# Value quarters of the cached attention: one per quarter in up to four slots, and a new home for the small parameter loads

### Which function is being tuned?

```python
past_k = cache_k[l][page_table].reshape(dec_b, past_len, ATT_HEADS, 2, HEAD_DIM)
past_v = cache_v[l][page_table].reshape(dec_b, past_len, ATT_HEADS, V_DIM)
...
p = jax.nn.softmax(jnp.concatenate(scores, axis=-1), axis=-1)
w = p[:, :, 0] - lam * p[:, :, 1]
outs.append(jnp.einsum('bhqk,bkhe->bqhe', w[..., off:off + n].astype(v.dtype), v, ...))
...
z_re = jnp.einsum('btgh,gph->btgp', uf, bb_re)      # bb from ssm_b_re, ssm_b_im
y = (jnp.einsum('btgp,ghp->btgh', x_re, c_re.astype(f32))
     - jnp.einsum('btgp,ghp->btgh', x_im, c_im.astype(f32)) + d_skip.astype(f32) * uf)
...
x = x + merged @ lp['w_out']                        # then the mixture of experts
```

### What does the change do?

- `value_slot`: value quarters 0 to 21 go by turns to slots 10 and 11, as before; quarters 22 to 31 go by turns to slots 10, 11, 6 and 7. Slots 6 and 7 held the last column block of `w_gate`.
- TensorE multiplies value quarters one per step: those of batch i - 1 in steps (i, 2), (i, 3), (i + 1, 0) and (i + 1, 1), where two stood in (i, 2) and two in (i, 3). In the last batch they stand as before. VectorE's `batch_out` moves from q = 0 to q = 1.
- `w_out1` and `w_out2`, which use slots 6 and 7, are loaded after the last value quarter was used.
- ScalarE issues nine small parameter arrays right after the constants, where it issued them, and six scan blocks with them, after the norm and the arrival of `w_in01`. The six scan blocks (`ssm_b`, `ssm_c`) are issued by SyncE between `w_in` and the first keys, with a semaphore of their own.

```diff
--- before.py
+++ after.py
@@ -60,7 +60,7 @@
 NEG = -1e30
 NSLOT = 12
 GROUP = 4
-N_SMALL = 15
+N_SMALL = 9
 
 
 CONST_COLS = {}
@@ -132,7 +132,7 @@
 for _name, _s in LOADS:
     _loads[_s] += 16
     SLOT[_name], LOADED[_name] = _s, _loads[_s]
-KSLOT, VSLOT = 8, 10
+KSLOT = 8
 
 
 FIRST = 9
@@ -164,6 +164,16 @@
         out[name] = at
         at += n
     return out
+
+
+def value_slot(v):
+
+    return 10 + v % 2 if v < 22 else (10, 11, 6, 7)[v % 4]
+
+
+def value_load(v):
+
+    return sum(value_slot(u) == value_slot(v) for u in range(v + 1))
 
 
 
@@ -333,10 +343,11 @@
         pages = sb("pages", [1, NB * NPG], I32)
 
         loaded = [sem(f"loaded{s}") for s in range(NSLOT)]
-        s_k, s_v = [sem(f"keys_loaded{s}") for s in range(2)], [sem(f"values_loaded{s}") for s in range(2)]
+        s_k = [sem(f"keys_loaded{s}") for s in range(2)]
+        s_v = {s: sem(f"values_loaded{s}") for s in (10, 11, 6, 7)}
         s_vec = sem("vectors_in")
         s_const, s_x, s_par, s_pages = sem("consts_in"), sem("x_in"), sem("params_in"), sem("pages_in")
-        s_subg = sem("head_gain_in")
+        s_subg, s_bc = sem("head_gain_in"), sem("scan_blocks_in")
         s_late, s_xagain, s_bias, s_gfin = sem("late_params_in"), sem("x_again_in"), sem("biases_in"), sem("final_gain_in")
         s_kvout, s_out = sem("kv_written"), sem("outputs_written")
         act_full, act_done = sem("act_bank_full"), sem("act_bank_emptied")
@@ -423,6 +434,12 @@
             sp.dma_start(pages[:, :], A["page_table"].rearrange("a b -> (a b)").unsqueeze(0)).then_inc(s_pages, 16)
             for c in range(4):
                 load_block("w_in", A["w_in"][0], c)
+            for i, name in enumerate(["ssm_b_re", "ssm_b_im"]):
+                sp.dma_start(bin_[:, i], A[name][0].rearrange("(j a) p h -> (a p) j h", a=2)).then_inc(s_bc, 16)
+            for i, name in enumerate(["ssm_c_re", "ssm_c_im"]):
+                for a in range(2):
+                    sp.dma_start(cdup[:, i, :, a * 64:(a + 1) * 64], A[name][0].rearrange("(c g) h p -> (g h) c p", c=NCT)
+                                 ).then_inc(s_bc, 16)
             sp.wait_ge(s_pages, 16)
 
             w_gate, w_bs, w_ba, w_out = A["w_gate"][0], A["w_branch_ssm"][0], A["w_branch_attn"][0], A["w_out"][0]
@@ -451,11 +468,11 @@
                 if idx == 25:
                     load("w_ba1", w_ba[256:512, :], 2)
                     load("w_out0", w_out[0:256, :], 2)
-                if idx == 26:
-                    load("w_out1", w_out[256:512, :], 2)
-                    load("w_out2", w_out[512:768, :], 2)
             sp.wait_ge(k_turned, NB * NPG)
             load("w_out3", w_out[768:1024, :], 2)
+            sp.wait_ge(v_used, NB * 4)
+            load("w_out1", w_out[256:512, :], 2)
+            load("w_out2", w_out[512:768, :], 2)
 
             def load_chunk(n, e, k):
 
@@ -522,19 +539,14 @@
                 (logdt[:, 0:2], A["ssm_log_dt"][0].rearrange("(j a) -> j a", a=2)),
                 (x0rows[:, 0, :], A["state_ssm_re"][0].rearrange("b (j a) p -> (b j) (a p)", a=2)),
                 (x0rows[:, 1, :], A["state_ssm_im"][0].rearrange("b (j a) p -> (b j) (a p)", a=2)),
-                (bin_[:, 0], A["ssm_b_re"][0].rearrange("(j a) p h -> (a p) j h", a=2)),
-                (bin_[:, 1], A["ssm_b_im"][0].rearrange("(j a) p h -> (a p) j h", a=2)),
             ]
-            for i, name in enumerate(["ssm_c_re", "ssm_c_im"]):
-                src = A[name][0].rearrange("(c g) h p -> (g h) c p", c=NCT)
-                for a in range(2):
-                    small.append((cdup[:, i, :, a * 64:(a + 1) * 64], src))
             for i, name in enumerate(["lambda_q1", "lambda_k1", "lambda_q2", "lambda_k2"]):
                 small.append((lamv[:, i, :], A[name][0].partition_broadcast(P)))
             for dst, src in small[:4]:
                 act.dma_start(dst, src).then_inc(s_vec, 16)
             act.dma_start(cst[:, :], A["consts"]).then_inc(s_const, 16)
-            assert len(small) == N_SMALL + 4
+            for dst, src in small[4:]:
+                act.dma_start(dst, src).then_inc(s_par, 16)
 
 
             act.wait_ge(s_x, 48)
@@ -548,9 +560,6 @@
             for t, (t0, n) in enumerate(TILES):
                 rms(t, n, normj, s_ssq)
 
-            wait_loaded(act, "w_in01")
-            for dst, src in small[4:]:
-                act.dma_start(dst, src).then_inc(s_par, 16)
             act.dma_start(subg, A["attn_subln_g"][0].partition_broadcast(P)).then_inc(s_subg, 16)
 
             def job(i):
@@ -786,9 +795,12 @@
             wait_loaded(pool, "w_in31")
             pool.wait_ge(s_pages, 16)
             for idx in range(4 * NB):
-                if idx >= 2:
-                    pool.wait_ge(v_used, idx - 1)
-                page_quarter(pool, cv, idx // 4, idx % 4, VSLOT + idx % 2, s_v[idx % 2])
+                earlier = [u for u in range(idx) if value_slot(u) == value_slot(idx)]
+                if earlier:
+                    pool.wait_ge(v_used, earlier[-1] + 1)
+                elif idx >= 2:
+                    pool.wait_ge(act_full, ACT_JOB["gate"] + 16)
+                page_quarter(pool, cv, idx // 4, idx % 4, value_slot(idx), s_v[value_slot(idx)])
                 if idx == 12:
                     pool.wait_ge(ps, 6)
                     pool.dma_start(ydram[NE * CAP:, :].rearrange("(p a) (c n) -> p (a c) n", p=64, n=256),
@@ -930,10 +942,11 @@
 
                 if s == 0:
                     pe.wait_ge(s_eTc, i + 1)
-                pe.wait_ge(s_v[s % 2], 64 * ((4 * i + s) // 2 + 1))
+                at_v = value_slot(4 * i + s)
+                pe.wait_ge(s_v[at_v], 64 * value_load(4 * i + s))
                 for j in range(4):
                     last = mm(psum[32 * j:32 * j + 32, 3, :], eT[:, s, 32 * j:32 * j + 32],
-                              ring[:, VSLOT + s % 2, j * 512:(j + 1) * 512], s == 0, s == 3 and j > 0)
+                              ring[:, at_v, j * 512:(j + 1) * 512], s == 0, s == 3 and j > 0)
                 last.then_inc(v_used, 1)
                 if s == 3:
                     mm(psum[0:32, 3, :], EnT, vt[0:NSMP, 2, :], False, True).then_inc(s_pvd, 1)
@@ -1045,16 +1058,23 @@
                     keys_turn(i, 2)
                     if i:
                         values(i - 1, 0)
+                    if i == NB - 1:
                         values(i - 1, 1)
                     scores(i, 1)
                 else:
+                    if q == 1 and i >= 2:
+                        values(i - 2, 3)
                     keys_turn(i, q)
                     if q == 0 and i:
                         scores(i - 1, 3)
+                    if q == 0 and i >= 2:
+                        values(i - 2, 2)
                     if q == 3:
-                        if i:
+                        if i == NB - 1:
                             values(i - 1, 2)
                             values(i - 1, 3)
+                        elif i:
+                            values(i - 1, 1)
                         scores(i, 2)
                     if GATE_AT <= idx < GATE_AT + 16:
                         gate(idx - GATE_AT)
@@ -1091,6 +1111,7 @@
                             last = tr(b[:, ct * P:(ct + 1) * P], bpad[:, c, ct, :])
                         last.then_inc(dve_full, 1)
                 if idx == 4:
+                    pe.wait_ge(s_bc, 96)
                     for c in range(2):
                         b = dbank()
                         for ct in range(NCT):
@@ -1532,7 +1553,7 @@
 
             for idx in range(4 * NB):
                 i, q = divmod(idx, 4)
-                if q == 0 and i >= 2:
+                if q == 1 and i >= 2:
                     batch_out(i - 2)
                 if idx == 0:
                     heads_in(2, "qks")
@@ -1561,6 +1582,7 @@
                     CP(x0T[:, :, :, :].rearrange("p c b j -> p c (b j)"),
                        job("x0")[:, 0:256].rearrange("p (c r) -> p c r", c=2)).then_inc(dve_done, 1)
                     fre, fim = bc(prmT[:, 2, :], 2, [P, NJ, GH]), bc(prmT[:, 3, :], 2, [P, NJ, GH])
+                    v.wait_ge(s_bc, 96)
                     for c, (ta, tb, op) in enumerate([(0, 1, ALU.subtract), (1, 0, ALU.add)]):
                         TT(t16a, bin_[:, ta], fre, ALU.mult)
                         step(TT(t16b, bin_[:, tb], fim, ALU.mult))
```

### Where does the old version spend its time?

One profiled execution on the slowest core, in us unless ns is written; L12 is line 12 of the kernel. 1 busy time (PEld: TensorE's weight loads), 2 busy tenths in 40 slices (PEclk: granted clock), 3 DMA queues, 4 the chain that ended last, 5 costly groups with the idle time before them and its releaser, 6 DMA issues.

```text
span 1736.4 us, 18598 instructions
## 1 busy us (share of the span) xinstructions
PE 1460.1 (84%) x6951; PEld 621.3 (36%) x6951; DVE 395.2 (23%) x932; ACT 302.7 (17%) x540; POOL 122.0 (7%) x217
## 2 busy tenths in 40 slices
PE   1897887966784979999999999999999999988890
PEld 1455444633452544333332332323323233222230
DVE  1324656642322251111101010010110101001004
ACT  1115445534421010000000000000000000000001
POOL 1000112011111000000000000000000000000003
PEclk7999888977886976999999999999999999999975
DMA  9345445759545232999999999999999999999954
GB/s 337 118 155 171 148 167 169 206 193 339 181 159 192 81 118 107 397 419 417 418 419 417 419 416 418 418 417 419 416 418 418 418 418 416 419 417 418 417 208 142
DMA packets 130760, 536.45 MB, mean 309 GB/s; under 512 B 20657, under 2 KB 21394, under 8 KB 96882
## 3 DMA queue, kind: packets, MB, share of 16 engines
q1 hardware_dynamic: 103842, 476.22, 68.8%
q0 software_dynamic: 15920, 51.66, 9.2%
q10 hardware_dynamic: 10912, 7.42, 1.5%
HBM read 519.37 MB, written 15.88 MB: 308 GB/s over the span
## 4 chain that ended last, share of the span: by engine, by line
PE 47%; DMA 37%; DVE 4%; issue 4%; ACT 3%; ACTq 2%; POOLq 2%; POOL 1%; SPq 0%; DVEq 0%
PE psum L844 44%; DMA ring<-in_w_gate_up 32%; PE psum L847 3%; DMA ring<-in_cache_v 3%; ACTq L553 2%; POOLq L406 1%; DMA ring<-in_w_down 1%; ACT arena L597 1%; DMA ring<-in_w_in 1%; DVE arena L1831 1%; POOL ring L407 1%; DMA ring<-expert_rows,rowi 0%; ACT L603 0%; ACT L588 0%; POOLq L407 0%
## 5 line engine op out<-in xcount | busy, mean ns | idle before, releaser
L844 PE MATMUL psum<-ring,arena 128*64 128x512 f32 (+2 forms) x3664 | 864.0, 616 | 121.7 <-DMA ring<-in_cache_v 60.7
L844 PEld LDWEIGHTS psum<-ring,arena 128*64 128x64 f32 (+2 forms) x3664 | 247.8, 138 | 673.5 <-issue 420.5
L844 PE MATMUL psum<-arena 128*32 128x128 f32 (+10 forms) x1982 | 356.8, 386 | 17.5 <-DVEq L1485 6.1
L844 PEld LDWEIGHTS psum<-arena 128*32 128x32 f32 (+3 forms) x1982 | 179.4, 158 | 209.0 <-issue 180.9
L1782 DVE TENSOR_SCALAR arena<-psum 128x256 f32<-128x256 f32 x66 | 24.9, 420 | 699.5 <-PE psum L844 699.5
L844 PE MATMUL psum<-arena,ring 128*128 128x288 f32 x480 | 141.6, 455 | 35.5 <-ACT arena L563 23.8
L844 PEld LDWEIGHTS psum<-arena,ring 128*128 128x128 f32 x480 | 101.1, 216 | 69.3 <-ACT arena L563 25.1
L802 POOL DMA_DIRECT2D expert_rows<-arena x66 | 34.9, 533 | 1112.9 <-ACT arena L740 1080.6
L407 POOL DMA_DIRECT2D ring<-in_cache_v x128 | 69.0, 539 | 472.6 <-PE psum L844 327.4
L597 ACT ACTIVATE arena<-psum 128x512 f32<-128x512 f32 x128 | 69.8, 595 | 148.0 <-PE psum L847 147.7
L847 PE MATMUL psum<-cst,arena 128*128 128x128 f32 (+2 forms) x291 | 50.7, 304 | 46.3 <-DMA cst<-in_consts 10.3
(11 more groups left out here) (219 smaller groups left out, 523.2 us busy)
## 6 DMA issues: line engine op xcount, KB each, us to landing
ring<-in_w_gate_up SPq DMA_DIRECT2D x264, 1024.0 KB, 21.0
ring<-in_w_down SPq DMA_DIRECT2D x132, 1024.0 KB, 26.2
ring<-in_cache_k SPq DMA_DIRECT2D x128, 256.0 KB, 4.0
ring<-in_cache_v POOLq DMA_DIRECT2D x128, 256.0 KB, 4.2
expert_rows<-arena POOLq DMA_DIRECT2D x66, 128.0 KB, 5.9
ring<-in_w_in SPq DMA_DIRECT2D x8, 1024.0 KB, 15.1
ring<-in_w_gate SPq DMA_DIRECT2D x8, 1024.0 KB, 6.9
expert_rows<-arena POOLq DMA_DIRECT2D x1, 4608.0 KB, 29.2
```

Source lines behind the costliest of these rows:

```text
L844: return nc.tensor.matmul(out, lhsT=a, rhs=b, start=start, stop=stop, skip_group_check=True)
```

### What were the times without the change?

| | us |
|---|---|
| median of 3 runs | 1738.63 (1738.15 to 1744.87) |
| the profiled execution | 1738.23 |
| its span | 1736.4 |
| TensorE busy in the span | 1460.1 (84%) |
| VectorE busy | 395.2 (23%) |
| ScalarE busy | 302.7 (17%) |
| mean granted TensorE clock | 0.912 of full speed |

### What was expected?

TensorE's program order ahead of the experts was taken to set the pace. From 1738.6 us, 20 us for the start and 55 us for the attention were subtracted, giving 1663 us, between 1644 and 1688.

### Faster or slower?

Run time went down by 5.3%.

The changed kernel takes 1648.85 us (median of 4, 1640.99 to 1652.66) against 1739.35 us for the kernel before (median of 4, 1738.15 to 1744.87). The ratio, estimated from all runs, is 0.9468, with a 95% interval of 0.9428 to 0.9508 (the two medians alone give 0.948). The profiled execution took 1649.14 us, with a span of 1647.2 us.

What follows compares the result with a forecast made beforehand.

Steps and rivals of the forecast that it cites:

- the lost clock: In the attention, matmuls slowed after value waits: about 2 us per batch, some 12 us, would be saved.
- what comes back: In the attention, 15 to 20 us of the saving would return as other waits and in the last batch.
- The attention: Attention steps: one value quarter per step removes TensorE's waits for values, net gain 50 to 57 us.
- The terms with their own bounds: Two net gains: 18 to 23 us before the attention, from freeing ScalarE, and 50 to 57 us in it.
- The start: First projection: ScalarE freed from scan-block issues, so TensorE's 22.64 us wait goes; net gain 18 to 23 us.
- The price: Before the norm on ScalarE: nine more issues stand ahead of it, costing some 1 to 2 us.
- What was held back for late keys: First keys queue behind the scan blocks on SyncE: at most a few us of waiting expected.
- The refill wait: Attention: with two steps (over 20 us) per slot refill, nearly all of TensorE's 60.7 us value waits go.
- three places forecast: Attention: waits for VectorE's scan, waits for ScalarE's copies, and the last batch, 15 to 20 us together.
- The slower rival: Scan blocks hold SyncE's queue, first keys and gate weights 30 us late, scan pace kept: about 1745 us; slower 0.02.
- the first step of the forecast: Ahead of the experts: TensorE's program order sets the pace; a microsecond saved there is one at the end.
- The output weights: Loaded late, while DMA is nearly idle: nothing expected from them.

### Why was the prediction right, and which terms were mis-sized?

- **The outcome.** The forecast was 1663 us in a range of 1644 to 1688 us; the kernel takes 1648.85 us, in the range, 14 us below the point. The mechanism was right, but two of its terms were too cautious in the same direction, the lost clock and what comes back. The attention was forecast to gain 50 to 57 us and gained 71.8 us in the trace. The terms with their own bounds gave 68 to 80 us in all, and the kernel gained 90.5 us: only the wider range around the sum held the result. The main cause of the gain is that TensorE no longer waits for refills of value slots: these waits fell from 60.7 us to 3.5 us, and the part of the change that does it, run alone, takes the kernel from 1740.5 to 1665.65 us. The second cause is that ScalarE no longer stands in long DMA issues while it should empty a PSUM bank: run alone, that part takes it from 1740.4 to 1719.8 us.
- **The start, forecast at 18 to 23 us: right.** TensorE's 22.64 us wait for ScalarE became 0.56 us, and the first key turn moved from 80.65 to 60.13 us, 20.5 us. The price was put too low, at 1 to 2 us for nine more issues on ScalarE: TensorE's first block starts 2.9 us later and takes 1.6 us longer. What was held back for late keys, a few us, made up for it. The scan blocks hold SyncE instead, 8.72 us for one of them, but the keys issued after them at 39.68 us were not needed before 60.13 us. The Trainium skill, DMA: Bandwidth & Descriptors, section "Why small descriptors are slow (HBM only)", says that each packet and each descriptor carries a fixed overhead, which weighs most on short pieces. The transfers agree as far as they go: the two arrays of 128 KB in pieces of 64 bytes took 12.3 and 11.3 us from issue to landing, a value or key load of 256 KB 4.5 and 4.2 us. But the scan blocks issued right behind them, in pieces of 256 bytes, took 3.1 and 4.7 us (two of each), so a part of the 12 us is queueing behind `w_in`, which no run here separates.
- **The refill wait, forecast to go nearly whole: right, 57.2 of 60.7 us.** It is the order that does it, more than the slots. One quarter per step in two slots throughout took 1663.8 us, with 17.1 us of value waits left, 14.1 us of it where quarters still stand in pairs; four slots with the old pairs took 1688.0 us, with 40.3 us left. In the stretch of the attention, from the first key turn to the last value product, the order alone is worth 54.1 us, the slots alone 28.9 us, both 71.8 us. Of the 3.5 us of waits that are left, 3.16 us are one wait of another kind, which the forecast did not have: a value quarter issued behind GpSimd's 4608 KB fill of the experts' rows took 24.6 to 27.1 us to land instead of 3.3 to 4.0 us.
- **The lost clock, forecast at some 12 us: mis-sized, 22.6 us.** I counted one slow gate block per batch (6.23 instead of 4.15 us). TensorE was busy 22.6 us less over the stretch for the same instructions, at a granted clock of 0.91 instead of 0.85; with no refills at all it was 0.94 and 29.5 us less. The levels are 1.2 and 2.4 GHz. The block that stood after 3.04 and 4.04 us of waiting took 6.23 us, and undisturbed ones 4.15 us, but the value products were slowed too: eight took 1.93 us at a granted clock of 0.50 behind the wait of 4.04 us, and 1.07 us at 1.00 behind the shorter one of 3.04 us. The Trainium skill, TensorE: Matmul & The Clock Gate, section "What's actually happening", says that "the default state is throttled, and activity releases the throttle". By that the clock rises when waits go, and the three stretches agree.
- **What comes back, forecast at 15 to 20 us: mis-sized, 8.0 us.** The waits for values fell by 57.2 us, but TensorE's idle time in the stretch by 49.2 us only; the difference came back in other waits. Of the three places forecast, one gave anything to speak of. The waits for the scan rose from 6.1 to 14.7 us. Those for ScalarE's copies stayed at 17.3 and 17.4 us, and those for its exponentials fell from 9.5 to 5.4 us. In the last batch no value wait is left. Waits for keys, 5.9 us, are new and were not forecast, and one wait for VectorE fell from 5.1 to 2.7 us.
- **Why the scan is waited for.** VectorE's output step of an earlier batch moved to a step where it must wait for TensorE's value product, 5.2 us in one batch, with the scan group behind it in program order. With only this output step put behind the scan group, the scan waits were 3.4 us and the stretch 393.7 instead of 401.3 us. Of these 7.6 us, 2.6 us were idle time, since other waits took the place of most of those for the scan, and 5.0 us busy time.
- **The waits for keys stay open.** They were 5.9 us with the new order and four slots, 2.4 us with the new order in two slots, and none with the old order in four. So they appear only with the new order, and were longer with the added slots; which transfers hold up the keys was not tested.
- **The slower rival did not occur.** I had given it 2%: scan blocks on SyncE's queue hold up the first keys, and VectorE's scan keeps the old pace of 57 us per batch. The keys came in time, and batches 2 and 3 took 48.2 us each from key turn to key turn, where they had taken 57.8 and 57.6 us.
- **From the stretch to the end.** The first expert matmul moved by 92.3 us and the span by 89.2 us, which bears out the first step of the forecast, that what is saved ahead of the experts is saved at the end. The output weights, now loaded later, were forecast to change nothing, and from the end of the stretch to the first expert matmul it took 123.35 us (123.27 before). The expert part took 1062.4 us after the change, and 1058.7 to 1061.9 us in five other kernels and in the one before, so the 3 us are given no cause.

### What carries over to other kernels?

When a consumer uses two buffers of a two-slot ring together and wants the next two shortly after, spreading its uses evenly hides the refill without a byte of memory; add slots for the places that can't be spread. Price such a wait with the slow matmuls after it: here refills cost 89 us where the waits showed 61. Look at what else stands in the queue of the engine that issues the refills: one 4608 KB transfer there stood ahead of the next quarter, which took over 24 us to land. When one wait is removed, count the idle time and the busy time and not that wait alone, since another can take its place. Issue arrays made of many short pieces from an engine that owes nobody anything at that time, and after moving a consumer later in a step, look at what stands behind it in program order on its engine.

### What did the runs show that I had not expected?

- A wait of 60.7 us was worth 89.1 us: with the refills left out altogether the stretch took 384.0 instead of 473.1 us, and 29.5 us of the gain was TensorE's busy time at a clock of 0.94 instead of 0.85.
- DMA issue is no small fixed cost on the issuing engine. Most issues of the small parameters took 0.3 to 0.8 us on ScalarE, but one array of 128 KB took 7.09 us (`ssm_b_im`) and one 10.43 us (`ssm_c_re`). Issued by SyncE behind `w_in`, they took 8.72 and 0.99 us. So the same issue can be long or short. The last of `w_in` had been issued at 17.0 us before and at 21.0 us after the change, and its loads took up to 16 and 20 us to land, so the long issues came mostly while `w_in` was arriving; what holds them was not tested.
- Removing a wait of 11.3 us for the scan lowered TensorE's idle time by 2.6 us only, and yet the stretch became 7.6 us shorter, since TensorE was busy 5.0 us less.
